# Encoder layer on eight cores: memory tokens prepared in the attention, powers on GpSimd, first gates moved, weight sums later

### What is the reference?

```python
def rms_norm(x, g):
    return x * lax.rsqrt(jnp.mean(x * x, axis=-1, keepdims=True) + EPS) * g

h = rms_norm(x, norm_mix)                       # (1, 8192, 2048)
q, k, v, zg, qm, gate_logits = jnp.split(h @ w_in, SPLIT_IDX, axis=-1)
# branch A: 8 query heads, 2 key/value heads, all 8192 keys
q = apply_axial_rope(rms_norm(q, q_norm)); k = apply_axial_rope(rms_norm(k, k_norm))
y_attn = self_attention(q, k, v) @ w_attn_o
# branch B: u * (W_s rms_norm(v) + b) in chunks of 128 tokens
u, v2 = jnp.split(jax.nn.gelu(zg), 2, axis=-1)
y_gmlp = (u * (einsum(w_spatial, rms_norm(v2, sgu_norm)) + b_spatial)) @ w_gmlp_o
# branch C: 256 memory tokens
km, vm = jnp.split(rms_norm(mem, mem_norm) @ w_mem_kv, 2, axis=-1)
y_mem = softmax(rms_norm(qm, mq_norm) * 128**-0.5 @ rms_norm(km, mk_norm).T) @ vm @ w_mem_o
g_a, g_g, g_m = jnp.split(jax.nn.sigmoid(gate_logits), 3, axis=-1)
x = x + (g_a * y_attn + g_g * y_gmlp + g_m * y_mem) @ w_out
h2 = rms_norm(x, norm_ffn)
x = x + jnp.square(jax.nn.relu(h2 @ w_ffn_up)) @ w_ffn_down
```

### What was edited?

- Attention's start: the first scores go ahead of the last query transposes, on other banks (`QB`), and the copy of tile 6 goes ahead of the rotation of tile 7.
- Memory tokens: mean squares, and the multiplication by the gain, are done by VectorE in units 12 to 15 of the attention, from a second layout `memN`; the token's factor is applied after the projection. The products with ones are gone, and the projections stand between the u products.
- Reciprocal roots for memory queries, memory keys and v come from GpSimd (`pow` with -0.5) in place of ScalarE's square root and VectorE's reciprocal.
- The first gates stand between v's products, on other banks.
- Feed-forward: ScalarE squares the first eight hidden tiles; VectorE's first sums are put in another order; the next group's weight sums come after the first addition of chunk 14.
- The residual leaves in 17 stores, the last two of 256 KB.
- At the start the x quarters of the two halves are loaded, and multiplied, in turn.

```diff
-    QB = [0, 2, 6]
+    QB = [2, 6, 0]
+    GB = lambda n: n % 2 if n >= 2 else 2 + n
@@ tensor
-        for hh in range(2):
-            for c in range(16):
+        for q in range(4):
+            for hh in range(2):
+                w.wait_ge(sg(f"d_x{hh}{q}"), 16)
+                for c in range(4 * q, 4 * q + 4):
...
-                w.wait_ge(sg("q_scl"), 8)
-                w.wait_ge(sg("q_cp"), 7)
+                w.wait_ge(sg("q_scl"), 7)
+                w.wait_ge(sg("q_cp"), 4 if GS * (g + 1) <= 4 else 7)
...
-        for g in range(NB):
+        scores(0)
+        q_tr(6)
+        for g in range(1, NB):
             scores(g)
...
+        mem_proj(0, 0)
         p3_tr(6)
-        mem_stat()
         zu(4)
+        mem_proj(1, 0)
         p3_tr(7)
         zu(5)
-        mem_proj(0, 0)
+        k_mem_tr(0)
+        mem_proj(0, 1)
         zu(6)
-        mem_proj(1, 0)
+        k_mem_tr(1)
+        mem_proj(1, 1)
         zu(7)
-        mem_proj(0, 1)
-        mem_proj(1, 1)
-        k_mem_tr(0)
-        k_mem_tr(1)
...
         m_out(2)
+        gate(0, 0)
         zv_mm(6)
         m_tr(2)
         m_out(3)
         zv_mm(7)
         m_tr(3)
+        gate(0, 1)
         zv_mix(0)
         zv_mix(1)
-        gate(0, 0)
+        m_out(4)
+        branch(0, 0)
+        gate(0, 2)
...
@@ vector
+            if tt == 7:
+                q_copy(6)
             q_rope(tt)
...
+            if u == 12:
+                mem_squares(0)
+            if u == 13:
+                mem_squares(1)
+                mem_root()
+            if u == 14:
+                mem_gain(0)
+            if u == 15:
+                mem_gain(1)
             out_copy(u, 0)
...
         for c in range(16):
             h2_norm(1, c)
-            if c >= 8:
-                relu_sq((c - 8) // 2, (c - 8) // 2, 0) if c % 2 == 1 else None
-        a_sums(0)
+        b_add(0)
+        a_sums(0)
+        b_add(1)
+        b_add(2)
...
-                if c == 12 and p < NPR:
-                    a_sums(p)
+                    if (c, t) == (14, 0) and p < NPR:
+                        a_sums(p)
@@ gpsimd
+        def nh_power(n):
+            w.wait_ge(sg("nh_ss"), n + 1)
+            w.wait_ge(sg("nh_out"), n)
+            pool.tensor_scalar(out=m_ss, in0=m_ss, scalar1=128.0 * EPS, scalar2=None, op0=ALU.add).then_inc(sg("p_eps"), 1)
+            w.wait_ge(sg("p_eps"), n + 2)
+            pool.tensor_tensor(out=m_rs, in0=m_ss, in1=m_half, op=ALU.pow).then_inc(sg("nh_rs"), 1)
...
+        for n in range(8):
+            nh_power(n)
         w.wait_ge(sg("p3_mm"), 8)
         load(wzv, wzv_d, sg("d_wzv"))
-        for n in range(GATE0, OUT0):
+        nh_power(8)
+        nh_power(9)
+        ring_load(0)
+        v_power(0, 4)
+        ring_load(1)
+        v_power(4, 8)
+        for n in range(2, OUT0):
             ring_load(n)
@@ sync
-        for cg in range(4):
-            w.wait_ge(sg("xdown"), 96 + 8 * (cg + 1))
-            sp.dma_start(out=outT[:, 4 * cg:4 * cg + 4, :], in_=xres[:, 4 * cg:4 * cg + 4, :]).then_inc(sg(f"d_out{cg}"), 16)
+        for c in range(15):
+            w.wait_ge(sg("xdown"), 96 + 2 * (c + 1))
+            sp.dma_start(out=outT[:, c, :], in_=xres[:, c, :]).then_inc(sg("d_out"), 16)
+        for t in range(2):
+            w.wait_ge(sg("xdown"), 127 + t)
+            sp.dma_start(out=outT[:, 15, t * 512:(t + 1) * 512], in_=xres[:, 15, t * 512:(t + 1) * 512]).then_inc(sg("d_out"), 16)
```

More of the change, by code:

```diff
@@ L70, in build @@
     memT_d = din("memT", [128, 16, 256])
+    memN_d = din("memN", [2, 128, 2048])
     wmkv_d = din("wmkv", [128, 16, 1024])
@@ L203, in build @@
     wmkv = B(44, [16, 1024], BF16)
-    memT = B(76, [16, 256], F32)
+    memN, memN_sq = B(124, [2048], F32), B(132, [2048], F32)
+    memT = B(124, [8, 256], F32)
     uT = B(92, [4, 1024], F32)
[L206 to L210, removed]
+    memn = B(132, [16, 256], BF16)
+    mem_ss, mem_rs = small[:, 4:6], small[:, 6:8]
+    mem_ms, m_half = small[:, 8:10], small[:, 12:16]
+    m_sq, m_qn = B(76, [512], F32), B(78, [512], F32)
+    m_ss, m_rs = B(80, [4], F32), B(80.5, [4], F32)
+    qmn = [B(81, [512], BF16), B(82, [512], BF16)]
     gt1 = [B(196, [512], F32), B(200, [512], F32)]
     gt2 = [B(198, [512], F32), B(202, [512], F32)]
-    mrs, mrs2 = B(204, [256], F32), B(205, [256], F32)
     vg = [B(76 + 2 * i, [512], F32) for i in range(8)]
@@ L355, in tensor_program @@
         w.wait_ge(sg("const"), 4)
-        for hh in range(2):
-            for c in range(16):
[L358 to L364, removed]
+        for q in range(4):
+            for hh in range(2):
+                w.wait_ge(sg(f"d_x{hh}{q}"), 16)
+                for c in range(4 * q, 4 * q + 4):
+                    w.wait_ge(sg("wkv_g"), c + 1)
+                    for sub in (2 * hh, 2 * hh + 1):
+                        i = mm(bank(KVB[sub]), xs[hh][:, c, (sub % 2) * 128:(sub % 2) * 128 + 128], wkv_g[:, c], c == 0, c == 15)
+                        if c == 15:
+                            i.then_inc(sg("kv_mm"), 1)
         for j in range(4):
@@ L415, in tensor_program @@
                 q_mm(tt + 2)
-            if tt >= 1:
+            if 1 <= tt < 7:
                 q_tr(tt - 1)
@@ L441, in values @@
             for j in (3, 0, 1, 2):
+                if u == 0 and mine[0][1] == 0:
+                    w.wait_ge(sg("q_scl"), 8)
                 if mine[0][1] == 0:
@@ L450, in values @@
             return m
-        for g in range(NB):
+        scores(0)
+        q_tr(6)
+        for g in range(1, NB):
             scores(g)
-        w.wait_ge(sg("const"), 5)
+        w.wait_ge(sg("const"), 6)
         ahead = NB
@@ L465, in tensor_program @@
                 m = values(g, u)
-            if g == (NS - 33) // GS:
-                m.then_inc(sg("v_half"), 1)
         def p3_mm(tt):
@@ L502, in zu @@
             m.then_inc(sg("zu_mm"), 1)
[L504 to L509, removed]
         def mem_proj(mt, half):
@@ L515, in mem_proj @@
             w.wait_ge(sg("d_wmkv"), 32)
-            w.wait_ge(sg("mem_sd"), 1)
-            w.wait_ge(sg("nh_ps"), 8)
+            if half == 1:
+                w.wait_ge(sg("nh_ps"), 7 + mt)
             for c in range(16):
@@ L627, in tensor_program @@
         m_scores(7)
[L628 to L642, removed]
         def gate(it, br):
@@ L648, in gate @@
             w.wait_ge(ring_sem(c), ring_val(c))
-            w.wait_ge(sg("gelu"), 16)
-            w.wait_ge(sg("sig"), n - 1)
+            if n < 2:
+                w.wait_ge(sg("m_exp"), 8)
+            else:
+                w.wait_ge(sg("gelu"), 16)
+            w.wait_ge(sg("sig"), n - 1 if n >= 4 else 0)
             wv = ring_of(c).rearrange("p a (b c) -> p (a b) c", c=128)
             for k in range(16):
-                i = mm(bank(n % 2), wv[:, br * 16 + k], hT[:, k, t * 512:(t + 1) * 512], k == 0, k == 15)
+                i = mm(bank(GB(n)), wv[:, br * 16 + k], hT[:, k, t * 512:(t + 1) * 512], k == 0, k == 15)
             i.then_inc(sg("gate_mm"), 1)
@@ L666, in branch @@
             w.wait_ge(sg("gated"), n - 1)
+            w.wait_ge(sg("sig"), n + 1 if n < 2 else 0)
             wv = ring_of(c).rearrange("p a (b c) -> p (a b) c", c=128)
@@ L670, in branch @@
             i.then_inc(sg("br_mm"), 1)
-        gate(0, 0)
+        zv_mm(3)
+        m_out(0)
+        zv_mm(4)
+        m_tr(0)
+        m_out(1)
+        zv_mm(5)
+        m_tr(1)
+        m_out(2)
+        gate(0, 0)
+        zv_mm(6)
+        m_tr(2)
+        m_out(3)
+        zv_mm(7)
+        m_tr(3)
+        gate(0, 1)
+        zv_mix(0)
+        zv_mix(1)
+        m_out(4)
+        branch(0, 0)
+        gate(0, 2)
+        m_tr(4)
+        m_out(5)
         zv_mix(2)
         zv_mix(3)
[L675 to L680, removed]
+        gate(1, 0)
+        branch(0, 1)
         m_tr(5)
@@ L684, in tensor_program @@
         zv_mix(5)
-        branch(0, 1)
+        gate(1, 1)
         branch(0, 2)
-        gate(1, 0)
         m_tr(6)
@@ L692, in tensor_program @@
         branch(1, 0)
-        gate(1, 1)
+        gate(1, 2)
         m_tr(7)
-        gate(1, 2)
         branch(1, 1)
@@ L757, in up_pair @@
             w.wait_ge(sg("b_sum"), 8)
+            w.wait_ge(sg("h2"), 32)
             w.wait_ge(sg("c22"), p - 1)
@@ L765, in up_pair @@
             product(bb, wt[:, 8:16, c2], h2T[:, 8:16, lo], False)
+            w.wait_ge(sg("b_dif"), 16)
             w.wait_ge(sg("f_u"), p + 1)
@@ L769, in up_pair @@
             w.wait_ge(sg("c21"), p + 1)
+            w.wait_ge(sg("b_sum"), 24)
             product(bb, wt[:, 8:16, c1], b_sum[1], False)
@@ L937, in nh_sq @@
                 w.wait_ge(sg("mem_proj"), n - 7)
+                w.wait_ge(sg("mem_rs"), 1)
             w.wait_ge(sg("nh_ss"), n)
[L939 to L943, removed]
+            if n < 8:
+                ev(m_sq, bank(b), AF.Square).then_inc(sg("nh_sq"), 1)
+            else:
```

(175 more changed lines are left out.)

### What did one profiled run look like?

How to read it: one execution, slowest core, us unless ns; L and a number is a source line. 1 busy time by engine, 2 the same in 40 slices (tenths; PEclk the granted TensorE clock), 3 DMA queues, 4 the chain that set the end, 5 groups by cost and what they waited for, 6 DMA issues and landing times.

```text
span 2450.3 us, 36044 instructions; the slowest of 8 cores (2438.0 to 2450.3 us)
## 1 busy us (share of the span) xinstructions
PE 2330.0 (95%) x14460; PEld 1189.7 (49%) x14460; DVE 833.0 (34%) x1368; ACT 974.2 (40%) x1165; POOL 51.9 (2%) x101
## 2 busy tenths in 40 slices
PE   5999998999999978799999999999989989999998
PEld 2444445777777633344444444444434434444443
DVE  2666573111100153522222221573244225323521
ACT  3666548999999835211111111222014003201400
POOL 1000000000000000000000000000000000000000
PEclk8999998999999989899999999999999999999999
DMA  9999605000010321355444456344534435343444
GB/s 187 176 186 184 117 5 119 28 27 27 18 24 14 70 35 35 56 90 84 81 69 69 82 109 153 69 69 70 86 70 86 72 66 103 70 77 73 91 103 137
DMA packets 27570, 201.53 MB, mean 82 GB/s; under 512 B 2960, under 2 KB 3216, under 8 KB 15120
## 3 DMA queue, kind: packets, MB, share of 16 engines
q0 software_dynamic: 13968, 153.26, 36.7%
q1 hardware_dynamic: 13440, 45.97, 5.9%
HBM read 344.09 MB, written 8.39 MB: 144 GB/s over the span
## 4 chain that ended last, share of the span: by engine, by line
PE 70%; ACT 19%; DVE 4%; DMA 3%; issue 3%; POOL 0%; DVEq 0%; ACTq 0%; POOLq 0%
PE psum L303 54%; ACT arena L810 18%; PE psum L752 15%; DVE arena L1110 2%; DMA arena<-wup 2%; DMA arena<-xT_all 1%; PE psum L329 1%; PE psum L306 1%; ACT L810 1%; PE psum L445 0%; DVE arena L1343 0%; DVE arena L1531 0%; DVE arena L1354 0%; DVE arena L1423 0%; DVE arena L1536 0%
## 5 line engine op out<-in xcount | busy, mean ns | idle before, releaser
L303 PE MATMUL psum<-arena 128*128 128x512 bf16 (+2 forms) x7844 | 1748.9, 377 | 90.6 <-DVE arena L1110 29.2
L303 PEld LDWEIGHTS psum<-arena 128*128 128x128 bf16 (+1 forms) x7844 | 745.1, 100 | 918.6 <-issue 142.2
L810 ACT ACTIVATE arena<-psum 128x1536 bf16<-128x1536 f32 (+4 forms) x568 | 600.3, 1181 | 1015.4 <-PE psum L752 515.6
L1110 DVE TENSOR_TENSOR arena<-arena,psum 128x512 f32<-128x512 f32 x392 | 269.1, 687 | 904.5 <-PE psum L303 730.7
L752 PE MATMUL psum<-arena 128*128 128x512 bf16 x1680 | 363.4, 379 | 5.4 <-DVE arena L1110 5.4
L810 ACT ACTIVATE arena<-arena 128x512 bf16<-128x512 f32 (+5 forms) x360 | 271.9, 766 | 242.6 <-DVE arena L1110 149.9
L1110 DVE TENSOR_TENSOR arena<-arena 128x512 f32<-128x512 f32 (+8 forms) x548 | 339.6, 659 | 59.3 <-DMA arena<-wup 24.2
L445 PEld LDWEIGHTS psum<-arena 128*128 128x128 bf16 x4096 | 260.5, 97 | 82.2 <-issue 1.9
L445 PE MATMUL psum<-arena 128*128 128x129 bf16 x4096 | 289.4, 219 | 0.3 <-ACT arena L810 0.3
L752 PEld LDWEIGHTS psum<-arena 128*128 128x128 bf16 x1680 | 164.2, 98 | 204.1 <-issue 6.3
L1282 DVE COPY arena<-psum 128x129 f32<-128x129 f32 x16 | 4.7, 292 | 393.3 <-PE psum L445 393.3
(11 more groups left out here) (45 smaller groups left out, 186.3 us busy)
## 6 DMA issues: line engine op xcount, KB each, us to landing
arena<-wp POOLq DMA_DIRECT2D x16, 2048.0 KB, 15.9
arena<-wup POOLq DMA_DIRECT2D x16, 2048.0 KB, 15.1
arena<-wdn POOLq DMA_DIRECT2D x16, 2048.0 KB, 15.3
arena<-xT_all POOLq DMA_DIRECT2D x30, 1024.0 KB, 13.0
arena<-wq SPq DMA_DIRECT2D x16, 512.0 KB, 14.2
arena<-xT_own SPq DMA_DIRECT2D x16, 512.0 KB, 3.5
arena<-wout POOLq DMA_DIRECT2D x4, 2048.0 KB, 17.8
arena<-xT_own SPq DMA_DIRECT2D x8, 1024.0 KB, 16.2
```

Source lines behind the costliest of these rows:

```text
L303: return pe.matmul(out, lhsT=lhsT, rhs=rhs, start=start, stop=stop)
L810: return act.activation(out=out, in_=in_, func=func, **kw)
L1110: return dve.tensor_tensor(out=out, in0=in0, in1=in1, op=op)
```

### What were the times without the change?

| | before |
|---|---|
| time, median of 3 runs | 2451.75 us (2449.76 to 2585.27) |
| the profiled execution's own time | 2452.11 us |
| its span, slowest of 8 cores | 2450.3 us |
| TensorE matmul (PE) busy | 2330.0 us (95%) |
| ScalarE (ACT) busy | 974.2 us (40%) |
| VectorE (DVE) busy | 833.0 us (34%) |
| GpSimd (POOL) busy | 51.9 us (2%) |
| chain that ended last | PE 70%, ACT 19%, DVE 4%, DMA 3%, issue 3% |
| ACT table loads | 24, 1283 ns each |

### Faster or slower?

The kernel now needs 3.0% less time.

| | before | after |
|---|---|---|
| time, median | 2451.42 us (2449.76 to 2585.27, 4 runs) | 2376.97 us (2375.33 to 2794.79, 4 runs) |
| ratio | | 0.9696, 95% interval 0.9674 to 0.9718 |
| span of the profiled execution | 2450.3 us | 2375.2 us |
| mean granted TensorE clock, eight cores | 0.979 to 0.983 | 0.993 to 0.996 |
| ScalarE table loads | 24 | 8 |

The highest time of each kernel is an execution in which the cores of one die were disturbed; the ratio leaves such executions out, the last experiment gives its two undisturbed times of four, and elsewhere leaving them out of the medians would move no difference by more than 0.3 us.

A forecast was written before the change was run, and what follows sets the result against it. TensorE was taken to set the end outside the attention, the exponentials inside it. Gains of some 34, 18, 3, 3.94 and some 4 us were summed to 63 us, giving 2389 us, range 2372 to 2414 us.

The forecast's parts named there:

- The stage behind the attention: Stage after the attention, TensorE idle 42 of 196 us: waits removed, idle time filled and a steadier clock gain some 34 us.
- The two long waits: Behind the attention: TensorE's 7.42 and 9.90 us waits for memory tokens' squares and normalization end with preparation in the attention.
- The other 25 us of idle time: Behind the attention: short links between VectorE, ScalarE and TensorE; moved gates and projections were expected to fill half.
- the products with ones: Behind the attention: these products go, saving about 3 to 5 us of their 8.27 us row.
- the steadier clock: Behind the attention, granted clock 0.90 before: a steadier one was named within the some 34 us, without its own size.
- The feed-forward groups: Feed-forward part: TensorE's 6.15 us wait for additions behind weights not landed goes, three times, 18 us.
- two blocks later: Feed-forward part: the weights VectorE stood 8.22 us before would be there two blocks later.
- The kernel's end: 6.5 us between the last store's issue and the span's end: a store an eighth as large should save 3 us.
- The attention's start: At the attention's start: the earlier copy takes off the 3.94 us wait.
- The feed-forward part's start: At the feed-forward part's start: the new order takes off some 4 us, of which one wait is 3.05 us.
- The x quarters: x quarters, loaded and multiplied in turn at the kernel's start: counted as nothing.
- The strongest way to a slower kernel: GpSimd's powers: at some 10 us each, ten in a row would delay memory queries and weight loads, about 2480 us.

The follow-up runs named there:

- the last experiment: The changed kernel with the next group's weight sums back behind chunk 12 of the down products: 2400.55 us and 2400.89 us, 23.7 us slower.

### Why was the prediction right?

The forecast was a gain of 63 us, to 2389 us; the gain was 74.5 us, to 2376.97 us, inside the range of 2372 to 2414 us. The mechanisms were right, and every size that was forecast came out low, two of them for the same reason: a wait was priced by its length, and what TensorE's clock loses behind it was counted as next to nothing.

- **The main cause of the measured gain** is that TensorE no longer waits in two places for work that can be done, or has been fetched, elsewhere in time. With the weight sums alone put back behind chunk 12 the kernel took 2400.6 to 2400.9 us, 23.7 us more. With the memory tokens' preparation, and the places of its projections, alone put back behind the attention it took 2399.41 us, 22.4 us more. The two make 46 of 74.5 us. The first gates put back alone cost 8.7 us (2385.68 us).
- **The stage behind the attention** was put at 34 us and gave 38.3 us. The two long waits for the memory tokens' squares and their normalization (7.42 and 9.90 us) went as forecast. The other 25 us of idle time were to be filled by half; all of TensorE's waits there fell from 41.8 to 13.7 us, so 11 of those 25 us went. The remaining 10 us of the stage's gain are the products with ones (which summed the squares) and the clock, 0.90 before and 0.99 after. The forecast's 34 us are 17.3 us for the two waits, 12.5 us for half of the rest and some 4 us for the products with ones, which leaves nothing for the steadier clock that it names. Undone singly, the preparation, the gates and the powers lengthen the stage by 23.5, 10.7 and 2.9 us, 37.1 of 38.3 us together.
- **The feed-forward groups** were put at 18 us, three waits of 6.15 us behind VectorE's weight sums, which themselves waited for a load, and gave 25.1 us. This is the term that was mis-sized most. That the weights would be there when the sums come later was right: the sums start 17.4 us after the load's issue, and the load takes 15 us to land. (The forecast said two blocks later; the sums moved by three blocks of 3.45 us, and by these numbers two would have put them some 1 us ahead of the landing.) But the forecast priced each wait by its length. Behind the wait of the kernel before, the view of windows shows this (length, busy us of PE, PEld, DVE, ACT and POOL, granted clock, DMA share, GB/s):

```profile
1788.40:1794.00 5.60, 5.53 (x14) 1.98 (x15) 0.53 (x1) 0.00 (x0) 0.00 (x0) 0.53 0.00 0
1794.00:1804.97 10.97, 10.97 (x52) 5.00 (x51) 2.06 (x3) 0.00 (x0) 0.00 (x0) 1.00 0.01 1
```

  Behind this wait of 6.15 us TensorE starts at the lower of its two levels, 1.2 GHz (0.53 over the first 5.6 us, weight loads 0.43 us apart), and then returns to 2.4 GHz; the 64 products behind the wait take 16.5 in place of 13.8 us. The wait of 6.15 us costs 8.8 us, and with the weight sums alone put back three waits of 18.9 us together cost 25.9 us. The Trainium skill, "TensorE: Matmul & The Clock Gate", section "HAM oscillation — how this bites in real kernels", says that a wait for data between runs of matmuls drops the clock, so that the next run starts slowly again; the trace agrees, with 0.53 behind the wait and 1.00 afterwards.
- **The kernel's end** was put at 3 us and gave 4.3 us: the last store of 256 KB lands in 2.0 us, the one of 2 MB in 6.3 us.
- **The attention's start** was put at 3.94 us and gave 5.6 us with the whole attention; the wait fell to 0.94 us, and the first scores now run ahead of the other wait there, which is 5.70 us long. **The feed-forward part's start** was put at 4 us and gave 4.6 us. No run took these parts singly; the traces alone show them.
- **The x quarters** were counted as nothing. The eight cores reach the last query product at a mean of 364.3 us after and 363.7 us before, with spreads of 5.4 and 3.4 us, so nothing can be told.
- **The strongest way to a slower kernel**, powers on GpSimd of some 10 us each, did not come: an addition takes 0.23 us and a power 1.04 us in GpSimd's timeline of the kernel after (start, us, instruction, idle time before it).

```profile
849.11 0.22 POOL L1671 TENSOR_SCALAR arena<-arena 128x4 f32<-128x4 f32 x1 [9.46 <-DVE arena L1327]
849.48 1.04 POOL L1673 TENSOR_TENSOR arena<-arena 128x4 f32<-128x4 f32 x1
```

  With the roots alone put back on ScalarE the kernel took 2378.81 us, 1.8 us more, though 14 table loads of 1.28 us came with them. Nearly all of them lie where ScalarE has time.

### What carries over to other kernels?

Where the engine that sets the end waits for a side computation, look for a stage in which that computation's engine idles and its inputs are already there; here the attention left VectorE over 20 us in each unit. In an engine's fixed order an instruction that waits for a load holds up all behind it, so place it by the load's issue plus its time to land, in blocks of the work around it. Price a wait of TensorE of several microseconds as its length plus the slow stretch behind it, here 6.15 us plus 2.7 us.

### What did the runs show of the hardware that was not expected?

- The loads' landing differs between cores, and the waits with it: with the weight sums back behind chunk 12, the 2 MB weight loads take a median of 12.4 us to land on one core and 15.6 us on another of the same execution, TensorE's three waits add up to 10.3 and 18.9 us there, and the spans are 2385.5 and 2399.0 us. The metric takes the slowest core, so such a wait costs nearer its longest than its mean.
- A reciprocal root of 128x4 values on GpSimd, as an addition and a power, takes 1.3 us and needs no table load. On ScalarE the root takes 0.30 us and VectorE's reciprocal 0.18 us, but a change of table 1.28 us each way. The Trainium skill, "ScalarE: Activation LUTs", section "What ACT_TABLE_LOAD costs", gives 1283 ns for the load itself; the traces agree, with a mean of 1283 ns in every kernel.
